# Decoder layer on eight cores: attention outputs turned by transposing transfers, context-key sums on VectorE

### Which function is being tuned?

```python
def reference(x, p, positions, ...):            # x (4, 4096, 2048) float32, one layer
    h = rmsnorm(x, g_norm[i])
    proj = h @ w_in[i]
    qa, ka, va, za, qb, kb, vb, fb, zb, ga, gb = jnp.split(proj, SPLIT_POINTS, axis=-1)
    qa = rope(qa.reshape(B, S, 8, 128), positions)            # ka alike
    oa = moba_attention(qa, ka, va)             # 3 best past blocks of 256 keys, and its own
    ya = (oa * jax.nn.silu(za)) @ w_branch_a[i]
    ob = fox_attention(qb, kb, vb, logf)        # causal, with a cumulated forgetting term
    yb = (ob * jax.nn.silu(zb)) @ w_branch_b[i]
    mixed = jax.nn.sigmoid(ga) * ya + jax.nn.sigmoid(gb) * yb
    x = x + mixed @ w_out[i]
    pg = jax.nn.sigmoid(rmsnorm(x, g_ple[i]) @ w_ple_gate[i])
    x = x + (p[i] @ w_ple_up[i]) * pg
    return rmsnorm(x, g_final)
```

### What was edited?

SyncE gets an item D right behind each O: a transposing transfer from `On` to `GT`, both in SBUF. VectorE's part of T then waits for this transfer, four steps behind the tile's end and not two, and multiplies `GT` by the gate in place. The transposes of TensorE, their copies through PSUM and their place in the rotation of the banks are gone. VectorE waits for the transfer, not for TensorE, before it writes an `On` buffer again. Apart from that, the sum of the two rotated halves of a context key (Kc, odd cores) is computed by VectorE with a semaphore of its own, `v_rs`, and not by GpSimd. Some buffers lie 16 bytes further on.

```diff
-            at = put(at, [("KT1", nk * 256), ("V1", nk * 258 + 2), ...
+            at = put(at, [("KT1", nk * 256), ("V1", nk * 258 + 18), ...
-            put(155728, [("WK", 12288), ("XST", 32768), ("KST", 2048)])
+            put(155744, [("WK", 12288), ("XST", 32768), ("KST", 2048)])
...
                 self.rope[g] = r
+                if kind == "Kc":
+                    self.n_rs = r + 1
...
                     add(("O", o))
+                    add(("D", o))
                     if o + 3 < len(self.qtiles) // 2:
                         add(("LC", o + 3))
-                    turn_due.append((n + 2, o))
+                    turn_due.append((n + 4, o))
...
     def turn_tile(self, o):
-        self.open_slot(("T", o))
-        self.close_slot(("T", o), "v_gt", o + 1)
         self.items.append(("T", o))
...
# sync_program
             elif kind == "KS":
...
-                    e.wait_ge(p_rp, P.rope[g] + 1)
+                    e.wait_ge(v_rs, P.rope[g] + 1)
...
+            elif kind == "D":
+                o = it[1]
+                n = TILES[P.qtiles[o][1]][1]
+                e.wait_ge(v_On, P.oend[o])
+                if o >= 2:
+                    e.wait_ge(d_gt[o % 2], 16 * (o // 2))
+                e.dma_start_transpose(out=B.GT[o % 2][:, 0:128 * n].rearrange("p (j q) -> p j q", q=128),
+                                      in_=B.On[o % 2][:, 0:n, :].rearrange("p j d -> p (j d)")).then_inc(d_ot[o % 2], 16)
...
# tensor_program
-            elif kind == "T":
-                o = it[1]
-                pk = bank(it)
-                if o == 0:
-                    e.wait_ge(d_constb, 16 * 2)
-                e.wait_ge(v_On, P.oend[o])
-                for j in range(TILES[P.qtiles[o][1]][1]):
-                    ins = e.transpose(out=pk[:].bitcast(BF16)[:, j * 128:(j + 1) * 128], in_=B.On[o % 2][:, j, :],
-                                      identity=identb[:])
-                ins.then_inc(pe_g, 1)
...
# vector_program
-                if r > 0:
-                    e.wait_ge(p_rp, r)
+                if 0 < r <= P.n_rs:
+                    e.wait_ge(v_rs, r)
+                elif r > P.n_rs:
+                    e.wait_ge(p_rp, r - P.n_rs)
...
+            elif kind == "R" and it[1][0] == "Kc":
+                g = it[1]
+                x = P.kst[g]
+                w = P.width(g[2])
+                if x >= 2:
+                    e.wait_ge(d_ks[x % 2], 16 * (x // 2))
+                e.wait_ge(v_rp, 3 * P.rope[g] + 3)
+                e.tensor_tensor(out=B.kst[x % 2][:, 0:w], in0=B.t1[:, 0:w], in1=B.t2[:, 0:w], op=ALU.add).then_inc(v_rs, 1)
...
# item O
                 if o >= 2:
-                    e.wait_ge(pe_g, P.done["T", o - 2])
+                    e.wait_ge(d_ot[o % 2], 16 * (o // 2))
...
# item T
                 e.wait_ge(v_z, P.zcount["Z", i, t, 0])
-                if o >= 2:
-                    e.wait_ge(d_gt[o % 2], 16 * (o // 2))
-                e.wait_ge(pe_g, s)
-                e.tensor_tensor(out=B.GT[o % 2][:, 0:w], in0=ps[P.bank[it]][:].bitcast(BF16)[:, 0:w],
+                e.wait_ge(d_ot[o % 2], 16 * (o // 2 + 1))
+                e.tensor_tensor(out=B.GT[o % 2][:, 0:w], in0=B.GT[o % 2][:, 0:w],
                                 in1=B.ZS[i % 2][:, q:q + w], op=ALU.mult).then_inc(v_gt, 1)
```

More of the change, by code:

```diff
@@ L70, in __init__ @@
         self.rope = {}
+        self.n_rs = 0
         self.turning = []
@@ L136, in memory @@
             m["SQ"] = at + 32768
-            at = put(at, [("KT1", nk * 256), ("V1", nk * 258 + 2), ("Q1", q), ("ZS1", q), ("CROW", 6144), ("P", 6144),
+            at = put(at, [("KT1", nk * 256), ("V1", nk * 258 + 18), ("Q1", q), ("ZS1", q), ("CROW", 6144), ("P", 6144),
                           ("SP", 6144), ("ON", 2048), ("GT", 2048), ("MASK", 8192), ("TAB", 8192)])
@@ L140, in memory @@
             m["RT"] = m["TAB"]
-            assert m["SQ"] + 12288 <= at <= 155728, at
-            put(155728, [("WK", 12288), ("TZ", 4096), ("SG", 2048), ("WV", 16384), ("VST", 8256), ("T12", 4096),
+            assert m["SQ"] + 12288 <= at <= 155744, at
+            put(155744, [("WK", 12288), ("TZ", 4096), ("SG", 2048), ("WV", 16384), ("VST", 8256), ("T12", 4096),
                          ("SEL", 2432), ("FLOG", 1024), ("CCOL", 1024)])
@@ L810, in build_program @@
     ri = sb("ri", [128, 2], F32)
-    ARENA = 207440
+    ARENA = 207456
     arena = sb("arena", [128, ARENA // 4], F32)
@@ L851, in build_program @@
     d_gt = [sem("d_gt%d" % i) for i in range(2)]
+    d_ot = [sem("d_ot%d" % i) for i in range(2)]
     d_sg = [sem("d_sg%d" % i) for i in range(3)]
@@ L880, in build_program @@
     p_rp = sem("p_rp")
+    v_rs = sem("v_rs")
     a_z = sem("a_z")
@@ L932, in build_program @@
     PGr = bf_at(77824, 32768).rearrange("p (c t) -> p c t", t=D)
[L933 to L936, removed]
+    wabr = [bf_at(155744 + 4096 * i, 2048).rearrange("p (c t) -> p c t", t=128) for i in range(3)]
+    mix = [bf_at(168032 + 4864 * i, 2432) for i in range(2)]
+    sgl = [bf_at(177760 + 9728 * i, 4864).rearrange("p (w t) -> p w t", t=2432) for i in range(2)]
+    xt = [f32_at(a, 2048) for a in (197216, 174080, 182272)]
     upr = bf_at(143360, 4096).rearrange("p (c t) -> p c t", t=D)
@@ L943, in build_program @@
     sig = [bf_at(194560 + 1024 * i, 512) for i in range(2)]
-    junk2 = bf_at(205392, 512)
-    junk3 = bf_at(206416, 512)
+    junk2 = bf_at(205408, 512)
+    junk3 = bf_at(206432, 512)
     class Buffers:
@@ L1185, in sync_program @@
                 if P.odd:
-                    e.wait_ge(p_rp, len(P.rope))
+                    e.wait_ge(p_rp, len(P.rope) - P.n_rs)
                     e.wait_ge(v_M, P.n_min)
@@ L1342, in tensor_program @@
                     else:
-                        e.wait_ge(p_rp, P.rope["Q", i, P.own[-1], 0] + 1)
+                        e.wait_ge(p_rp, P.rope["Q", i, P.own[-1], 0] + 1 - P.n_rs)
                     if P.odd:
@@ L1395, in tensor_program @@
                 pk = bank(it)
+                if i == 8:
+                    e.wait_ge(d_constb, 16 * 2)
                 e.wait_ge(v_sel, 2 * (i - 7))
@@ L1879, in vector_program @@
                 w = P.width(t)
-                s = P.done[it]
                 q = local(P, t)
                 e.wait_ge(v_z, P.zcount["Z", i, t, 0])
-                if o >= 2:
-                    e.wait_ge(d_gt[o % 2], 16 * (o // 2))
-                e.wait_ge(pe_g, s)
-                e.tensor_tensor(out=B.GT[o % 2][:, 0:w], in0=ps[P.bank[it]][:].bitcast(BF16)[:, 0:w],
+                e.wait_ge(d_ot[o % 2], 16 * (o // 2 + 1))
+                e.tensor_tensor(out=B.GT[o % 2][:, 0:w], in0=B.GT[o % 2][:, 0:w],
                                 in1=B.ZS[i % 2][:, q:q + w], op=ALU.mult).then_inc(v_gt, 1)
@@ L1894, in vector_program @@
                     e.wait_ge(p_win, 2)
-                    e.wait_ge(p_rp, P.rope["K", i, P.own[-1], 0] + 1)
+                    e.wait_ge(p_rp, P.rope["K", i, P.own[-1], 0] + 1 - P.n_rs)
                     if P.odd:
@@ L2076, in gpsimd_program @@
                 e.memset(B.kbarb, 0.0).then_inc(p_win, 1)
-            elif kind == "R" and it[2] == 2:
+            elif kind == "R" and it[2] == 2 and it[1][0] != "Kc":
                 g = it[1]
@@ L2084, in gpsimd_program @@
                     dst = B.KT[a % 2][:, c:c + w]
-                elif gk == "Q":
+                else:
                     q = local(P, t)
                     dst = B.Q[a % 2][:, q:q + w]
[L2088 to L2092, removed]
                 e.wait_ge(v_rp, 3 * r + 3)
```

### What does the profiler show before the change?

The page is one execution under the profiler, slowest core; times in us unless marked ns, Lnnn a source line. Parts: engine busy times, 40 slices in busy tenths (PEclk is TensorE's granted clock), DMA queues, the critical chain, the costliest instruction groups (busy, mean ns, idle before and its releaser), DMA issues.

```text
span 2972.4 us, 65329 instructions; the slowest of 8 cores (2915.3 to 2972.4 us)
## 1 busy us (share of the span) xinstructions
PE 2856.6 (96%) x19482; PEld 1619.7 (54%) x19482; DVE 1643.5 (55%) x3406; ACT 1396.2 (47%) x2601; POOL 459.4 (15%) x569
## 2 busy tenths in 40 slices
PE   5999988999999999999999999999999899999998
PEld 2444444445666666666566666666666555444443
DVE  5745433224777667776886776586574144333333
ACT  3433210104777777777566655565566300133333
POOL 0000012110100010000121121122111133222322
PEclk9999999999999999999999999999999999999999
DMA  7465534334534534434455456466556676822221
GB/s 210 176 177 144 127 95 112 96 105 97 90 86 89 113 62 91 93 67 91 79 128 122 114 133 132 108 135 140 114 128 127 192 214 201 254 100 73 108 74 74
DMA packets 216771, 362.05 MB, mean 122 GB/s; under 512 B 43856, under 2 KB 165840, under 8 KB 208336
## 3 DMA queue, kind: packets, MB, share of 16 engines
q1 hardware_dynamic: 160720, 249.33, 27.3%
q0 software_dynamic: 26432, 94.29, 19.5%
q10 hardware_dynamic: 29280, 14.16, 1.8%
HBM read 381.08 MB, written 97.12 MB: 161 GB/s over the span
## 4 chain that ended last, share of the span: by engine, by line
PE 86%; DMA 5%; DVE 4%; issue 2%; SPq 1%; ACT 1%; POOL 0%; DVEq 0%; ACTq 0%; POOLq 0%
PE ps L1322 33%; PE ps L1319 15%; PE ps L1369 10%; PE ps L1347 9%; PE ps L1418 6%; PE ps L1468 6%; PE ps L1427 5%; DMA arena<-MK_s 2%; DMA KT_s<-arena 1%; DMA arena<-GT_s 1%; DVE arena L1739 1%; PE ps L1478 1%; DVE arena L1753 1%; SPq L1233 0%; DMA arena<-w_main 0%
## 5 line engine op out<-in xcount | busy, mean ns | idle before, releaser
L1322 PE MATMUL ps<-arena 128*128 128x384 bf16 (+1 forms) x6400 | 1422.5, 346 | 29.9 <-DMA arena<-w_main 24.6
L1322 PEld LDWEIGHTS ps<-arena 128*128 128x128 bf16 x6400 | 623.2, 98 | 440.0 <-issue 46.9
L1605 ACT ACTIVATE arena<-arena 128x384 bf16<-128x384 f32 (+3 forms) x880 | 532.9, 620 | 228.2 <-DVE arena L1835 195.3
L1369 PEld LDWEIGHTS ps<-arena 128*128 128x128 bf16 x5408 | 441.5, 98 | 310.9 <-issue 39.6
L1369 PE MATMUL ps<-arena 128*128 128x129 bf16 x5408 | 595.8, 221 | 11.7 <-DVE arena L1855 5.1
L1609 ACT ACTIVATE arena<-ps 128x384 bf16<-128x384 f32 (+3 forms) x880 | 438.2, 498 | 319.6 <-PE ps L1347 317.8
L1347 PE MATMUL ps<-arena 128*128 128x384 bf16 (+3 forms) x1760 | 581.1, 330 | 5.9 <-DVE arena L1835 5.7
L1835 DVE TENSOR_TENSOR arena<-ps,arena 128x384 f32<-128x384 f32 (+3 forms) x880 | 489.3, 565 | 165.5 <-PE ps L1347 154.8
L1319 PE MATMUL ps<-arena 128*128 128x512 bf16 x2048 | 496.0, 384 | 10.2 <-DVE arena L1753 9.8
L1855 DVE TENSOR_TENSOR arena<-arena 128x384 bf16<-128x384 bf16 (+2 forms) x832 | 341.9, 425 | 198.1 <-ACT arena L1609 190.0
L1319 PEld LDWEIGHTS ps<-arena 128*128 128x128 bf16 x2048 | 201.4, 99 | 215.8 <-issue 26.0
(11 more groups left out here) (117 smaller groups left out, 1760.4 us busy)
## 6 DMA issues: line engine op xcount, KB each, us to landing
arena<-w_main POOLq DMA_DIRECT2D x96, 512.0 KB, 5.9
arena<-MK_s SPq DMA_DIRECT2D x80, 384.0 KB, 5.4
arena<-V_s SPq DMA_DIRECT2D x16, 1032.0 KB, 5.5
arena<-w_v POOLq DMA_DIRECT2D x32, 512.0 KB, 10.0
arena<-x_T SPq DMA_DIRECT2D x16, 1024.0 KB, 8.9
arena<-SG_s SPq DMA_DIRECT2D x16, 832.0 KB, 6.7
arena<-x_tok SPq DMA_DIRECT2D x13, 1024.0 KB, 4.9
arena<-x_T SPq DMA_DIRECT2D x16, 768.0 KB, 7.1
```

What stands on the lines that cost most here:

```text
L1322: ins = e.matmul(pk[:, 0:w], lhsT=B.wk[P.wk[gk, a] % 3][:, c, :], rhs=B.hT[t][:, c, :], start=(c == 0), stop=(c == NCH - 1))
L1369: ins = e.matmul(ps[b][:, col:col + 129], lhsT=B.PT[n % 6][:, j * 128:(j + 1) * 128], rhs=B.V[par][:, kt, :], start=(kt == 0 and j == j0), ...
L1605: e.activation(out=B.PT[n % 6][:, c_lo:w], in_=B.Sp[n % 3][:, c_lo:w], func=AF.Exp, bias=B.ccol[:, i, kt:kt + 1], scale=1.0).then_inc(a_P, 1)
```

### How fast was the old version?

| what | value |
|---|---|
| time, median of 3 runs | 3002.26 us (2969.88 to 3290.26) |
| time of the profiled execution | 2974.0 us |
| its span on the slowest core (core 5) | 2972.4 us |
| spans of the odd cores | 2964.0 to 2972.4 us |
| spans of the even cores | 2915.3 to 2924.5 us |
| TensorE (PE) busy | 2856.6 us, 96% |
| VectorE (DVE) busy | 1643.5 us, 55% |
| ScalarE (ACT) busy | 1396.2 us, 47% |
| GpSimd (POOL) busy | 459.4 us, 15% |
| chain that ended last | PE 86%, DMA 5%, DVE 4%, issue 2%, SPq 1%, ACT 1% |
| GpSimd's sum of two rotated halves, L2094 | 104 of them, 121.3 us, mean 1167 ns |

### What was expected?

The prediction took TensorE to bound the kernel, with core 5, an odd core, setting the end. Gains of 24 + 1 less 8 us, about 17 us off a run near 2985, gave 2970 us, range 2940 to 3065.

### What happened to the run time?

The edit cost 6.4% of the run time.

| what | before | after |
|---|---|---|
| time, median | 2986.07 us (4 runs, 2967.29 to 3290.26) | 3173.3 us (4 runs, 3161.5 to 3178.96) |
| ratio to the kernel before | | 1.0644, 95% interval 1.055 to 1.0739: slower |
| span, odd cores | 2964.0 to 2972.4 us | 3135.7 to 3172.7 us |
| span, even cores | 2915.3 to 2924.5 us | 2971.6 to 2984.0 us |
| mean granted clock, odd cores | 0.988 to 0.990 | 0.960 to 0.966 |

A forecast was written before the change was run, and what follows sets the result against it.

The forecast's parts named there:

- how late a transfer lands: Gating on odd cores: transfer starts near 1216.2, lands near 1219, perhaps 1 to 3 us late behind mask loads; 8 us charged.
- What was hidden: Attention steps: VectorE's results are used about 2 us after they are made, so most of a transfer's lateness is hidden.
- The move of the sums: Context keys, GpSimd to VectorE: worth next to nothing, 1 us, since TensorE waited only 1.3 us for this rotation.
- What left TensorE: Attention windows: 208 matmuls turning the outputs, 22.2 us plus 1.5 us idle before them, a gain of at most 24 us.
- The rival in the prediction: Transposing transfers take some 8 us, stalling each of 64 tiles about 3.3 us: about 3160 us; slower by over 2%, 0.18.

### Why was the prediction wrong?

The forecast was 2970 us, no change; measured was 3173.3 us, 6.4% slower. The main cause: on the slowest core, an odd one, 15 of the 64 transposing transfers are issued right behind a batch of weight casts of GpSimd (four, in the first window five) and land up to 20.4 us later, while VectorE, which works in order, reaches the gating some 4 us behind the tile's end and stands there 11 to 18 us, in all 226.2 us of 268.0. TensorE, which needs VectorE's results of the attention steps, stands 224.1 us for them. With the gating and its store moved to 20 steps behind the tile's end (10 on even cores) and nothing else changed, the kernel took 2943.74 us; with the casts held back to a stretch without transfers it took 2979.02 and 3004.56 us; with only the key load behind the transfer moved it still took 3163.38 us.

**The step that failed: how late a transfer lands.** The prediction took the landing of a plain store of the same size, 2.7 us, and of a mask load, 5.4 us, both medians, let a transfer be late by 1 to 3 us, and charged 8 us in all. The start and the room were sized well: at the stall in which VectorE stands from 1252.93 us on, SyncE was held by its stores of gates until 1250.69 and issued the transfer 1.6 us after the output was ready (1.5 forecast), and VectorE reached the gating 3.7 us after it (4.2 forecast). The median landing was about right too, 3.6 us. But medians say nothing of one tile in four. The trace of before had it: the store of the gated tiles, which nobody waits for, took up to 20.1 us to land, and the load of keys took 16.3 us as its median. Its lines for that store and for that load, in this order:

```profile
DMA to landing us min/median/max: 1.6/2.0/20.1
...
DMA to landing us min/median/max: 3.6/16.3/20.6
```

With the key load moved away from the casts, it lands in 5.6 us. The Trainium skill, "DMA: Bandwidth & Descriptors", section "Issuing engines are not separate DMA queues", says that whichever engine starts a transfer, it runs on the same 16 DMA engines and interleaves with the rest. The trace agrees: in the 21 us from 1251 us on, around this stall, those engines were busy all the time (share 1.03).

**What was hidden.** VectorE's results were taken to be used about 2 us after they are made. That roughly held: 37 waits of VectorE, 268.0 us, became 224.1 us on TensorE, where some 11 us had stood before the change, so 1.2 to 1.5 us of each was hidden. Against waits of 15 us this slack is nothing.

**The clock was left out.** The prediction had no term for the clock. Core 7 has sixteen stalls of over 6 us (6.6 to 16.6), and behind every one its first instruction group is slow: a matmul of 512 columns takes 0.58 or 0.59 us and not 0.38, one of 384 columns 0.48 and not 0.33, four of 129 columns 0.59 and not 0.39. Four stretches of the kernel after around the same stall (from:to, length, busy us of PE, PEld, DVE, ACT and POOL with their instructions, then the granted clock, the DMA share and GB/s), then matmuls of the same stretch:

```profile
1230.00:1251.00 21.00, 21.00 (x168) 13.24 (x167) 14.81 (x29) 16.37 (x29) 3.42 (x7) 1.00 0.18 47
1251.00:1272.00 21.00, 4.94 (x38) 2.73 (x36) 2.80 (x5) 2.53 (x4) 1.31 (x3) 0.74 1.03 146
1272.00:1293.00 21.00, 20.68 (x161) 13.01 (x160) 16.00 (x34) 15.32 (x26) 0.00 (x0) 0.94 0.07 16
1293.00:1314.00 21.00, 20.99 (x171) 13.57 (x169) 14.90 (x33) 14.42 (x26) 1.09 (x2) 1.00 0.52 112
```

```profile
1254.59 0.38 PE L1359 MATMUL ps<-arena 128*128 128x512 bf16 x1
...
1271.69 0.58 PE L1359 MATMUL ps<-arena 128*128 128x512 bf16 x1 [16.06 <-DVE arena L1849]
1272.07 1.06 PE L1334 MATMUL ps<-arena 128*128 128x512 bf16 x2
...
1275.11 0.38 PE L1359 MATMUL ps<-arena 128*128 128x512 bf16 x1
1275.32 0.59 PE L1334 MATMUL ps<-arena 128*128 128x512 bf16 x2
```

After 16 us of standing still two matmuls of L1334 take 1.06 us, and 3.3 us later 0.59: the clock had fallen from 2.4 to 1.2 GHz and came back. Over the kernel TensorE is busy 36.9 us longer than with the late gating, for the same matmuls, on the same core, at a mean granted clock of 0.960 against 0.991. Some 4 us of this is not the clock but the ends of matmuls that otherwise overlap the next one (an estimate: 25 more gaps, 0.16 us each).

**The move of the sums was worth 31 us, not 1.** The prediction read only how long TensorE waited for the rotation itself (1.3 us) and left the 24.6 us of wait for weights beside it as a matter of the transfer. But the transfer was issued late by GpSimd, behind the very sums that the change takes away. The move alone, on the kernel before, took 2944.11 us against 2975.15. In the changed kernel TensorE waits only 1.2 us for weights there, so the 200 us are what is left of a larger loss: 230 us against the late gating.

**What left TensorE was about half of what was counted.** The prediction took the 208 transposes at the 22.2 us of their group, with 1.5 us of wait in front of them 24 us. But 22.2 us is the time in which a transpose was in flight, and matmuls overlap. Two rows of the kernel before, core 5:

```profile
1239.71 0.39 PE L1380 MATMUL ps<-identb,arena 128*128 128x128 bf16 x4
1239.93 0.34 PE L1369 MATMUL ps<-arena 128*128 128x129 bf16 x3
```

Four transposes are in flight for 0.39 us, and the next matmul starts 0.22 us after the first of them. At 0.055 us each, all 208 took some 12 us of TensorE's time (an estimate from these rows). Of this the odd cores lose 5.5 us again in the kernel with the late gating: in the stage behind the windows TensorE waits 5.0 to 8.0 us for the load of the gated outputs, against 0.8 to 2.2 us with the sums moved alone. That leaves 6 to 7 us. In the profiled pair the odd cores end 8 us earlier on average (2926.5 to 2937.2 us against 2939.5 to 2942.9), over three executions of each kernel only 3 us; the rest of the difference is not settled. The even cores, with 304 transposes each, gain 34 us over the same executions. There the projections also waited 32 us for VectorE's rotation to free a bank, and 1.4 to 1.7 us once the turning was gone from TensorE and the banks. The even cores don't set the time: the kernels take 2943.74 us and 2944.11. So the part of the change that was meant to gain is worth next to nothing even when nobody waits for it.

**The rival in the prediction** named the right time for another reason: it had each of the 64 transfers take 8 us, for which it gave about 3160 us (64 stalls of 3.3 us are 211 us, and on top of its 2985 us less the gain of 25 that is 3171). The time came near that, but 49 of the transfers cost 42 us of VectorE's time together, and the other 15 are far slower than 8 us (14 to 20). A charge for every tile and a charge for one tile in four call for different remedies.

### What carries over to other kernels?

Before an engine that works in order is made to wait for a transfer, look at the longest landing of like transfers in the trace, not the median, and at what other engines issue in the same microseconds; then put the wait behind the longest one, if the work can run later at little cost (here 20 steps in place of 4 took 3173 us down to 2944). When a wait for a transfer is found, ask when it was issued and what stood ahead of the issue: an engine that issues loads and computes as well can be the cause. Count the work that leaves an engine by the distance between starts, not by the busy time of its group, where instructions overlap. And an item without waits does not stay where the list has it; only a wait pins it.

### What did the runs show of the hardware?

- Issuing a transposing transfer kept SyncE 1.17 to 1.18 us as a rule, the plain store of the same tile 0.32 us. It landed in 2.3 us at the least and 3.6 us as the median, the plain store in 1.6 and 1.7 us in the same kernel. The Trainium skill, "Advanced Engine Details and Errata", section "X-Bar Transpose (TRN2)", has transposing transfers as fast as regular ones; at 96 to 128 KB the measurement differs, and decides.
- The 64 transposing transfers added 28672 packets and 6.82 MB to SyncE's queue (189392 packets and 256.15 MB against 160720 and 249.33 MB), some 240 bytes a packet. With the gating late, the kernel with them took no longer than the one with the sums moved alone (2943.74 us and 2944.11).
- Four casts issued together by GpSimd (the last lands 15.8 us after its issue, median) slowed the transfers of SyncE issued just behind them: a key load of 608 KB from 5.6 to 16.9 us (medians), a transpose of 96 KB from a median of 3.6 to as much as 20.4 us.
- At the granted clock of 1.00 a matmul of 128 columns was in flight 0.22 us, but four in a row were followed by the next matmul 0.22 us after the first had started: 0.055 us each.
